# Group means from split, rounded operands instead of float32 ones, with the scores kept to two PSUM banks

### What is the reference?

```python
def group_layer_norm(x, g, b, n_groups):
    xf = x.astype(jnp.float32).reshape(shp[:-1] + (n_groups, shp[-1] // n_groups))
    mu = jnp.mean(xf, axis=-1, keepdims=True)
    var = jnp.mean(jnp.square(xf - mu), axis=-1, keepdims=True)
    y = ((xf - mu) * lax.rsqrt(var + EPS)).reshape(shp)
    ...
def hgrn2_branch(zq, zf, zi, zg, lb, onorm_g):
    ...
    o = rms_norm(o, onorm_g.reshape(HG_HEADS, HG_HEAD_DIM))
    ...
```

### What does the change do?

The matrix of 1/128 is copied once to a rounded tile. The three operands of a mean (convolution sum, centred square, head output square) are each split into a high part (ScalarE, AVGHI) and a low part (VectorE, SQLO or HSQLO), and the mean is two rounded products added up in PSUM for each half. The variance's product moves behind the scores of level 4, the root and the output of the convolution move later on ScalarE, and the normalization moves behind update 5 on VectorE. The scores of levels 2 to 7 alternate between banks 4 and 5, and their waits change with that. The last taps are cut differently, with the head's low part between them.

```diff
--- before.py
+++ after.py
@@ -182,6 +182,9 @@
         QUERIES, KEYS, VALUES, GATE_S = ([SLOT[k0], SLOT[k1]] for k0, k1 in ((1, 9), (2, 8), (3, 10), (4, 11)))
         PAD = part(6 * T, (2 * T,))[:, 0:CONV_K - 1 + T]
         KMIX = part(7 * T + HALF, (HALF,))
+        MEANR = sb("MEANR", [P, P], F32R)
+        AVGHI = rounded("AVGHI", "arena", 24 * T, [P, T])
+        SQLO, HSQLO = rounded("SQLO", "RC", 2 * T, [P, T]), rounded("HSQLO", "RC", 3 * T, [P, T])
         QDEC, GPROD, KDEC = SLOT[12], SLOT[14], SLOT[24]
         FORGET = [SQUARES[:], SLOT[13]]
         ACC = [SLOT[15], ROW[1]]
@@ -229,6 +232,11 @@
         s_gp = sem("s_gp")
         s_upd = sem("s_upd")
         s_mix = sem("s_mix")
+        s_meanr = sem("s_meanr")
+        s_acchi = sem("s_acchi")
+        s_acclo = sem("s_acclo")
+        s_sqlo = sem("s_sqlo")
+        s_hsqlo = sem("s_hsqlo")
         s_aprod = sem("s_aprod")
         s_amask = sem("s_amask")
         s_kdt = sem("s_kdt")
@@ -299,7 +307,7 @@
             return v[:, HALF:T].rearrange("p (c t) -> p c t", t=P)
 
         LOW, HIGH = banks(4), banks(6)
-        SCORES = [LOW] + [PS[:, b, :] for b in (6, 4, 5, 4, 6, 5, 6)]
+        SCORES = [LOW] + [PS[:, b, :] for b in (6, 4, 5, 4, 5, 4, 5)]
 
         with nc.Block() as block:
             @block.sync
@@ -437,11 +445,12 @@
                         last = pe.transpose(banks(0)[:, c * P:(c + 1) * P], VT[:, c * P:(c + 1) * P], ident)
                     last.then_inc(s_vturn, 1)
 
-                def mean_of(o, v, done):
+                def mean_of(o, hi, lo, done):
 
                     for h in range(2):
-                        last = pe.matmul(o[:, h * HALF:(h + 1) * HALF], mean, v[:, h * HALF:(h + 1) * HALF],
-                                         start=True, stop=True)
+                        for r, v in enumerate((hi, lo)):
+                            last = pe.matmul(o[:, h * HALF:(h + 1) * HALF], MEANR[:], v[:, h * HALF:(h + 1) * HALF],
+                                             start=(r == 0), stop=(r == 1))
                     last.then_inc(done, 1)
 
                 def scores(i, q):
@@ -458,12 +467,8 @@
                     else:
                         pe.wait_ge(s_upd, LEVELS * i + q - 1)
                         pe.wait_ge(s_mix, LEVELS * i + q)
-                    if q in (2, 3, 4):
-                        pe.wait_ge(s_amask, (LEVELS + 1) * i + (1, 1, 3)[q - 2])
-                    elif q == 5:
-                        pe.wait_ge(s_croot, i + 1)
-                    elif q >= 6:
-                        pe.wait_ge(s_amask, (LEVELS + 1) * i + (4, 6)[q - 6])
+                    if q >= 2:
+                        pe.wait_ge(s_amask, (LEVELS + 1) * i + max(1, q - 1))
                     if q == 0:
                         for c in range(NT):
                             last = pe.matmul(LOW[:, c * P:(c + 1) * P], keys[:, c * P:(c + 1) * P],
@@ -478,24 +483,26 @@
                     last.then_inc(s_aprod, 1)
 
                 def conv_mean(c):
-                    pe.wait_ge(s_conv, c + 1)
+                    if c == 0:
+                        pe.wait_ge(s_meanr, 1)
+                    pe.wait_ge(s_acclo, c + 1)
                     pe.wait_ge(s_amask, (LEVELS + 1) * c + 2)
-                    mean_of(HIGH, ACC[c % 2], s_mu)
+                    mean_of(HIGH, AVGHI, SQLO, s_mu)
 
                 def conv_var(c):
-                    pe.wait_ge(s_csq, c + 1)
-                    mean_of(HIGH, SQ, s_cvar)
+                    pe.wait_ge(s_sqlo, c + 1)
+                    mean_of(HIGH, AVGHI, SQLO, s_cvar)
 
                 def turn_keys(i):
                     pe.wait_ge(s_upd, LEVELS * (i + 1))
-                    pe.wait_ge(s_amask, (LEVELS + 1) * i + 7)
+                    pe.wait_ge(s_amask, (LEVELS + 1) * (i + 1))
                     for c in range(NT):
                         last = pe.transpose(LOW[:, c * P:(c + 1) * P], KEYS[i % 2][:, c * P:(c + 1) * P], ident)
                     last.then_inc(s_kdt, 1)
 
                 def state_steps(i):
                     pe.wait_ge(s_kdec, i + 1)
-                    pe.wait_ge(s_amask, (LEVELS + 1) * (i + 1))
+                    pe.wait_ge(s_croot, i + 1)
                     pe.wait_ge(s_vev, i + 1)
                     for c in range(NT):
                         last = pe.matmul(HIGH[:, c * P:(c + 1) * P], KDEC[:, c * P:(c + 1) * P],
@@ -512,8 +519,8 @@
                     last.then_inc(s_o, 1)
 
                 def head_mean(i):
-                    pe.wait_ge(s_osq, i + 1)
-                    mean_of(HIGH, HSQ, s_oms)
+                    pe.wait_ge(s_hsqlo, i + 1)
+                    mean_of(HIGH, AVGHI, HSQLO, s_oms)
 
                 def turn_tokens(m):
                     pe.wait_ge(s_scaled, m + 1)
@@ -560,9 +567,9 @@
                     conv_mean(i)
                     second_half(n + 1)
                     scores(i, 3)
-                    conv_var(i)
                     first_half(n + 2)
                     scores(i, 4)
+                    conv_var(i)
                     second_half(n + 2)
                     scores(i, 5)
                     first_half(n + 3)
@@ -654,7 +661,15 @@
 
                 def conv_square(c):
                     act.wait_ge(s_cent, c + 1)
-                    act.activation(SQ, ACC[c % 2], ACT.Square).then_inc(s_csq, 1)
+                    act.activation(SQ, ACC[c % 2], ACT.Square)
+                    act.drain()
+                    split_hi(act, AVGHI[:], SQ).then_inc(s_csq, 1)
+
+                def conv_hi(c):
+                    act.wait_ge(s_conv, c + 1)
+                    if c:
+                        act.wait_ge(s_oms, c)
+                    split_hi(act, AVGHI[:], ACC[c % 2]).then_inc(s_acchi, 1)
 
                 def conv_root(c):
                     act.wait_ge(s_cvar, c + 1)
@@ -691,7 +706,9 @@
                     act.wait_ge(s_o, i + 1)
                     if i:
                         act.wait_ge(s_ohead, i)
-                    act.activation(HSQ, LOW, ACT.Square).then_inc(s_osq, 1)
+                    act.activation(HSQ, LOW, ACT.Square)
+                    act.drain()
+                    split_hi(act, AVGHI[:], HSQ).then_inc(s_osq, 1)
 
                 def root_of(m):
                     act.wait_ge(s_x[m], 16)
@@ -723,6 +740,7 @@
                 root_of(7)
                 tokens_hi(6)
                 tokens_hi(7)
+                split_hi(act, MEANR[:], mean).then_inc(s_meanr, 1)
                 upper(2)
                 act.wait_ge(s_lb, 1)
                 act.activation(t0, t0, ACT.Exp)
@@ -747,6 +765,7 @@
                     mix(i, 1)
                     if i:
                         head_root(i - 1)
+                    conv_hi(i)
                     upper(n + 2)
                     evacuate(n)
                     upper(n + 3)
@@ -755,13 +774,13 @@
                     conv_square(i)
                     evacuate(n + 1)
                     mix(i, 4)
-                    conv_root(i)
                     upper(n + 4)
                     mix(i, 5)
-                    conv_out(i)
+                    conv_root(i)
                     evacuate(n + 2)
                     upper(n + 5)
                     mix(i, 6)
+                    conv_out(i)
                     if i + 1 < NHEAD:
                         values(i + 1)
                     mix(i, 7)
@@ -877,6 +896,18 @@
                 def centre(c):
                     dve.wait_ge(s_mu, c + 1)
                     dve.tensor_tensor(ACC[c % 2], ACC[c % 2], HIGH, ALU.subtract).then_inc(s_cent, 1)
+
+                def conv_lo(c):
+                    dve.wait_ge(s_acchi, c + 1)
+                    split_lo(dve, SQLO[:], ACC[c % 2], AVGHI[:]).then_inc(s_acclo, 1)
+
+                def square_lo(c):
+                    dve.wait_ge(s_csq, c + 1)
+                    split_lo(dve, SQLO[:], SQ, AVGHI[:]).then_inc(s_sqlo, 1)
+
+                def head_square_lo(i):
+                    dve.wait_ge(s_osq, i + 1)
+                    split_lo(dve, HSQLO[:], HSQ, AVGHI[:]).then_inc(s_hsqlo, 1)
 
                 def norm(c):
                     dve.wait_ge(s_croot, c + 1)
@@ -992,6 +1023,7 @@
                     if i:
                         head(i - 1)
                     taps(c, 3, 5)
+                    conv_lo(i)
                     update(i, 1)
                     masked(i, 0)
                     masked(i, 1)
@@ -1002,14 +1034,15 @@
                     taps(c, 5, 8)
                     update(i, 3)
                     masked(i, 3)
+                    square_lo(i)
                     taps(c, 8, 11)
                     lower(n + 4)
                     update(i, 4)
-                    norm(i)
                     masked(i, 4)
                     taps(c, 11, 14)
                     lower(n + 5)
                     update(i, 5)
+                    norm(i)
                     masked(i, 5)
                     taps(c, 14, 17)
                     update(i, 6)
```

(7 more changed lines are left out.)

### What did one profiled run look like?

How to read it: one execution, slowest core, us unless ns; L and a number is a source line. 1 busy time by engine, 2 the same in 40 slices (tenths; PEclk the granted TensorE clock), 3 DMA queues, 4 the chain that set the end, 5 groups by cost and what they waited for, 6 DMA issues and landing times. The chain is left out here.

```text
span 2910.4 us, 33765 instructions
## 1 busy us (share of the span) xinstructions
PE 2719.5 (93%) x12640; PEld 2148.8 (74%) x12640; DVE 1652.7 (57%) x2524; ACT 1234.8 (42%) x1733; POOL 206.3 (7%) x183
## 2 busy tenths in 40 slices
PE   7999999999998999999999998999999989599993
PEld 5888888888876887768777697777767668477772
DVE  5788888888532314434324233666767663666664
ACT  4244443434421214634433424555555542266661
POOL 0010111110100000000000000000000000442213
PEclk9999999999999999999999998999999999699997
DMA  5333232332335120112112020000000131899997
GB/s 183 109 120 123 87 102 94 105 105 98 127 119 188 48 102 22 44 58 70 46 50 65 29 80 21 24 15 24 15 24 16 58 75 45 342 358 341 356 363 269
DMA packets 168688, 329.06 MB, mean 113 GB/s; under 512 B 17831, under 2 KB 125480, under 8 KB 154840
## 3 DMA queue, kind: packets, MB, share of 16 engines
q1 hardware_dynamic: 152952, 289.25, 28.5%
q0 software_dynamic: 14720, 34.64, 3.2%
q10 hardware_dynamic: 864, 3.15, 0.3%
HBM read 293.94 MB, written 100.16 MB: 135 GB/s over the span
## 5 line engine op out<-in xcount | busy, mean ns | idle before, releaser
L398 PE MATMUL PS<-UHI,WHI 128*128 128x512 f32 x1008 | 416.0, 413 | 4.1 <-DVE ULO L127 4.1
L398 PE MATMUL PS<-ULO,WHI 128*128 128x512 f32 x1008 | 400.3, 397 | 0.0
L398 PE MATMUL PS<-UHI,WLO 128*128 128x512 f32 x1008 | 400.2, 397 | 0.0
L127 DVE TENSOR_TENSOR WLO<-arena,WHI 128x1024 fp32r<-128x1024 f32 x94 | 115.3, 1226 | 213.9 <-ACT WHI L123 213.8
L398 PEld LDWEIGHTS PS<-UHI,WHI 128*128 128x128 f32 x1008 | 190.6, 189 | 52.3 <-issue 5.5
L398 PEld LDWEIGHTS PS<-ULO,WHI 128*128 128x128 f32 x1008 | 190.7, 189 | 47.6 <-issue 5.5
L398 PEld LDWEIGHTS PS<-UHI,WLO 128*128 128x128 f32 x1008 | 190.3, 189 | 46.4
L1238 PE MATMUL PS<-U2HI,WHI 128*128 128x512 f32 x480 | 193.0, 402 | 2.7 <-DVE WLO L127 2.7
L1238 PE MATMUL PS<-U2HI,WLO 128*128 128x512 f32 x480 | 189.5, 395 | 0.0
L1238 PE MATMUL PS<-U2LO,WHI 128*128 128x512 f32 x480 | 189.4, 395 | 0.0
L1888 PE MATMUL PS<-arena 96*128 96x512 f32 (+3 forms) x384 | 155.1, 515 | 12.5 <-ACTq L2030 10.3
(11 more groups left out here) (458 smaller groups left out, 5895.8 us busy)
## 6 DMA issues: line engine op xcount, KB each, us to landing
arena<-in_w_in SPq DMA_DIRECT2D x88, 512.0 KB, 4.0
xd_dram<-in_x SPq DMA_DIRECT2D x32, 768.0 KB, 6.8
y_dram<-in_x SPq DMA_DIRECT2D x32, 768.0 KB, 6.7
arena<-in_w_gate SPq DMA_DIRECT2D x13, 1024.0 KB, 7.2
arena<-in_w_up SPq DMA_DIRECT2D x13, 1024.0 KB, 11.4
arena<-in_w_down SPq DMA_DIRECT2D x13, 1024.0 KB, 14.0
arena<-in_w_out SPq DMA_DIRECT2D x32, 256.0 KB, 2.6
RB<-in_w_gate SPq DMA_DIRECT2D x7, 1024.0 KB, 7.3
```

What stands on the lines that cost most here:

```text
L127: return eng.tensor_tensor(dst, src, hi.bitcast(F32), ALU.subtract)
L398: last = pe.matmul(o[:, h * HALF:(h + 1) * HALF], x[:, k, :], y[:, k, h * HALF:(h + 1) * HALF], start=(k == r == 0), stop=(k == ND - 1 and ...
```

### How fast was the old version?

| | |
|---|---|
| time, median of 3 | 2914.78 us (2914.42 to 2917.72) |
| profiled execution | 2912.4 us, span 2910.4 us |
| mean granted TensorE clock | 0.971 |
| busy, whole span | PE 2719.5 us (93%), DVE 1652.7 (57%), ACT 1234.8 (42%), POOL 206.3 (7%) |
| busy in 440 to 560 us, inside the loop over the heads | PE 120.0 of 120, DVE 101.2, ACT 47.2, POOL 16.5; granted clock 1.00 |
| one head, start of L899 to start of the next | 398.95 to 486.96, 88.0 us |
| VectorE idle in that head, the gaps that the timeline prints | 0.81 before L855 at 410.81 (update 2), 0.35 before L879 at 412.46 (centring), 1.53 before L127 at 427.12, 2.13 before L127 at 460.88, 3.26 before L127 at 483.09 |

### What happened to the run time?

Run time went up by 0.8%.

The kernel became slower: 2938.7 us (median of 4, 2935.24 to 2943.09) against 2914.74 us, a ratio of 1.008 with a 95% interval of 1.0066 to 1.0094. The prediction was 2925 us in a range of 2898 to 2940.

The account below looks back on a forecast made before the run. TensorE was taken as busy throughout the loop over the heads, with VectorE and ScalarE close behind. Six heads about 2.1 us longer, the last 2 shorter, the first near zero: about +10 us, so 2925 us, range 2898 to 2940.

Parts of the forecast that it names:

- TensorE gains 2.3 us a head from three means: In each head, a float32 mean's 1.71 us on TensorE becomes four rounded products, 0.95; 18 us over eight heads.
- The chain to the end of the seventh update grows by 3.4 us: On VectorE and ScalarE, split work and the moved root, less idle time, move that end from 452.43 to about 455.9.
- The wait behind the root: VectorE waits an estimated 2.4 us for the next projection's weight split, behind the 4.7 us root on ScalarE.
- The split work ahead of it: Before the keys turn: adds 1.05 for a high part and twice 1.3; idle times of 1.2 and 1.53 come off.
- the list of VectorE's idle times: Idle time taken up: 1.2 us before the second update and the centring, 1.53 before the weight split.
- Turning the keys waits for the seventh update: On TensorE, the turning waits for that update with only 0.6 us of slack, so it begins 2.8 us later.
- The last mean gives 0.77 us back: After the turning of the keys, the cheaper last mean returns 0.77 us; a full head becomes about 2.1 longer.
- Six heads like that, the last one 2 us shorter, the first near zero: Over the eight heads: six about 2.1 us longer, the last without taps gains 2, the first near zero; about +10.
- The way to the other side: In the heads, early weight splits and a root costing VectorE nothing keep TensorE's saving whole: 2896 us; chance of faster 0.27.

### Why was the prediction right in its direction and short in its size?

**Main cause.** The loop over the heads was bound by TensorE with only 0.6 us of slack to a chain through VectorE and ScalarE. The change made TensorE's part shorter and that chain longer, and the largest single piece is a matter of order: ScalarE does the convolution's inverse root (4.7 us with its two table loads) behind the fifth mix, ahead of the weight split that VectorE needs next. Putting the root ahead of that mix alone brought the kernel from 2938.7 to 2918.75 us, a head from 91.1 to 88.6. The second piece is the bank of the level 7 scores, 0.9 us a head, 2928.72 us when undone alone. With both the kernel took 2912.09 us, no longer measurably different from before (ratio 0.9992, 0.9982 to 1.0001). Without the three low parts, and all else as changed, it took 2923.67 us and a head 89.3: the amount of split work counts as well, but less than its order.

A head falls into three pieces: the chain through ScalarE and VectorE from the head root's table load to the end of the seventh update; the step from there to the turning of the keys on TensorE; and the way from the turning to the next head's table load. In the kernel before they are bounded by these rows and the end of the seventh update at 452.43:

```profile
389.27 1.28 ACT L647 ACT_TABLE_LOAD   x1
...
453.04 1.04 PE L493 MATMUL PS<-square,arena 128*128 128x128 f32 x8
...
477.29 1.28 ACT L647 ACT_TABLE_LOAD   x1
```

and in the changed kernel by these, the seventh update's end at 463.35 and the turning at 464.37:

```profile
397.53 1.28 ACT L654 ACT_TABLE_LOAD   x1
...
488.65 1.28 ACT L654 ACT_TABLE_LOAD   x1
```

The same for one full head of each run, in us:

| kernel | chain | to the turning | to the next table load | head |
|---|---|---|---|---|
| before | 63.16 | 0.61 | 24.25 | 88.0 |
| changed | 65.82 | 1.02 | 24.28 | 91.1 |
| changed, root ahead of the fifth mix | 63.33 | 1.01 | 24.28 | 88.6 |
| changed, scores of level 7 in a bank of their own | 65.85 | 0.05 | 24.30 | 90.2 |
| changed, without the low parts | 64.05 | 1.01 | 24.27 | 89.3 |
| changed, root and bank put right | 63.33 | 0.06 | 24.31 | 87.7 |
| changed, one tap moved back | 65.81 | 1.02 | 24.28 | 91.1 |
| changed, root and bank put right, one tap moved back | 63.31 | 0.05 | 24.32 | 87.7 |

With all split work in place the chain is 63.3 us when the root stands ahead of the mix: the place of the root makes 2.5 of the 2.7 us by which the chain grew. The variance's product and the normalization stand in that run where the change put them, so their moves cost the chain next to nothing.

**TensorE gains 2.3 us a head from three means.** Nearly right. From the start of the convolution's mean to the next scores it took 7.33 us before (410.54 to 417.87) and 6.64 after (419.81 to 426.45). The first two rows are of the kernel before, the third of the changed one:

```profile
410.54 1.88 PE L443 MATMUL PS<-RC,square 128*128 128x512 f32 x4
...
417.87 1.05 PE L476 MATMUL PS<-arena 128*128 128x128 f32 x8
```

```profile
426.45 1.05 PE L481 MATMUL PS<-arena 128*128 128x128 f32 x8
```

The variance gives 0.72, so about 2.1 for three. The gain was there and had no effect on the time, since TensorE then waited.

**The chain to the end of the seventh update grows by 3.4 us.** Right in kind, too large by 0.7: it grew from 63.16 to 65.82 us, so by 2.7 (the forecast's own terms add up to 3.3). The wait behind the root was forecast at 2.4 and measured at 2.43. The split work ahead of it was over-priced: counted from the table load, the fourth update starts 39.24 us after it before (428.51) and 39.40 after the change (436.93), 0.16 later where the forecast's terms make 0.9. Of that difference 0.43 us is idle time in front of the first update (404.83 in the kernel before), which the list of VectorE's idle times had left out and which the first low part took up too.

**Turning the keys waits for the seventh update.** This step failed. In the changed kernel the scores of level 7 stand in bank 5, one of the two into which the keys are turned, so the turning must wait for the mask of level 7, one step behind the update: it started at 464.37 us where the update had ended at 463.35. Before, it waited for the mask of level 6 only. The edit was in the diff; the prediction put the new waits of the banks at nothing. It is a term of 1.0 us, and with the bank changed alone a head was 0.9 us shorter.

**The last mean gives 0.77 us back.** This failed too. From the evacuation of the turned keys to the next head root's table load it took 23.17 us before (454.12 to 477.29) and 23.18 after (465.47 to 488.65). Behind TensorE's projection ScalarE still does a sigmoid of the next group, a mix and the table load, 2.5 us in all in the kernel before (476.11 to 478.58), and the mean, 1.7 us and started at 475.91, was done within that time:

```profile
476.11 0.60 ACT L618 ACTIVATE arena<-PS 128x512 f32<-128x512 f32 x1 [4.59 <-PE PS L398]
```

What another engine's work covers gives nothing back when it gets shorter.

So a head grew by 2.7 - 0.6 + 1.0 = 3.1 us, as measured (88.0 to 91.1), not by 2.1; the over-priced chain hid a part of what the other two steps missed.

**Six heads like that, the last one 2 us shorter, the first near zero.** Right in the count, not for the first head. The first output product starts 3.0 us later (225.93 against 222.92 us), with the same waits for level 7 (0.78 us) and the turning (1.05 us) in front of it. Between the output products, five heads then add 3.1 each and a sixth 3.5 (89.2 for 85.8), and the last gives 2.3 back (90.7 for 93.0). The chain thus makes 3.0 + 5 x 3.1 + 3.5 - 2.3 = 19.7 us.

**Nothing was forecast of the clock.** Two of the five heads are 93.0 us long instead of 91.1. In each TensorE idles 2.0 us at the head's start and then works some 4 us at a lower granted clock (0.57 in the mean from 491 to 495 us, 0.63 from 584 to 588), its products 0.43 us apart instead of 0.24: the lower of its two levels, 1.2 GHz, before it comes back to 2.4. Together the two are 3.8 us longer, which with the 19.7 make the 23.5 us by which the last output product starts later (865.24 against 841.78). About 1.5 us in each is the clock and 0.35 the longer wait: with the root ahead of the mix the same waits of 2.0 us were followed by no fall, and the heads behind them took 88.96 instead of 88.61 us. With one tap moved back, which cut that wait to at most 0.7 us, the fall was gone in the profiled run, all full heads took 91.1 and the kernel 2934.23 us. Of the two waits of 2.0 us a fall followed both in the changed kernel, one with root and bank put right, and none with either of them alone. Why it comes in one run and not in another stays open.

**The way to the other side, 2896 us, where the followers keep up and the saving stands whole.** No run came near. With the root ahead of the mix, the scores of level 7 in a bank of their own and one tap moved back, all in one kernel, it took 2908.94 us (ratio 0.9978, 0.9968 to 0.9988) and a head 87.67. The table of pieces shows why it cannot in this order: two of the three means lie beside the 63.3 us of the chain on the other engines, and the third is covered by ScalarE at the end of the 24.3 us behind the turning. In those 24.3 us TensorE never waits and ScalarE waits for it time and again, so TensorE sets their length, but no mean counts in it. A head is then at least 63.3 + 24.3 = 87.6 us, and of TensorE's 2.1 us only 0.3 reach the time of a full head. The last stretch of the profiled run, which has no taps, is 3.3 us shorter than before (89.69 for 93.01 us). A full head of less than that would need less work in the chain or other places for it; this was not tried.

**The table loads.** The root's length is half table loads: 1.28 us each, with the activation 0.02 us behind the load's end (438.90 + 1.28 to 440.20). "ScalarE: Activation LUTs" of the Trainium skill, section "What ACT_TABLE_LOAD costs", states about 1283 ns for the load and about 1380 ns of drain on top, 2.66 us for every switch to a different set. This trace agrees on the load and shows no such drain. By the page's sum a root would take, as an estimate, some 2.8 us more than the 4.7 measured; the measurement decides.

### What carries over to other kernels?

When the bound engine has other engines close behind it, read its slack to them before pricing what it saves: here it was 0.6 us in a head of 88, and a saving of 2.1 that put 2.7 on the followers' chain and 1.0 on a bank's wait could only lose. Ask too which part of the loop the bound engine paces alone, and whether the saved work lies in it: here 24.3 of the 88 us, with no mean that counts. Work that moves later on an in-order engine is priced by what stands behind it: put it into idle time of that engine once its input is there (here the last 3.3 of 7 us), not behind the step that ends it. And when a buffer's rotation changes, ask of every later writer which reader it must now wait for.

### What was unexpected of the hardware?

A wait of 2.0 us on TensorE was twice followed by about 4 us at the lower of its two clocks, which made the head 1.5 us longer, while waits of 1.64 us in the same trace were not followed by one. In other runs of the same loop waits of 2.0 us were followed by it once in two or not at all; the one wait of 2.9 to 3.7 us, about 10 us ahead of the last output product, was followed by a fall in each of the eight traces.
